# LRU gate products on high and low parts, one early weight buffer fewer, and softmax and u splits in another order

### Which function is being tuned?

```python
def mixer_sublayer(h, mem, ...):
    u = rms_norm(h, g_pre)
    z = u @ w_in
    y_a = rg_lru(causal_depthwise_conv(z[..., :D_RNN], conv_w, conv_b), w_r, b_r, w_i, b_i, lam)
    ...                                  # q, k, v, log_f of 8 heads of 128
    y_b = forgetting_attention(q, k, v, log_f)
    mem_k, mem_v = ...                   # rms_norm(mem) @ w_mem_kv
    y_c = memory_attention(mq, mem_k, mem_v)
    gates = sigmoid(z[..., OFF_GATE:...] + b_gate)
    merged = gates[0] * (y_a @ w_pa) + gates[1] * (y_b @ w_pb) + gates[2] * (y_c @ w_pc)
    return h + rms_norm(merged @ w_o, g_post)

def rg_lru(x, w_r, b_r, w_i, b_i, lam):  # 8 blocks of 128 channels
    xb = x.reshape(bsz, s, 8, 128)
    r = sigmoid(einsum('bshi,hij->bshj', xb, w_r) + b_r)
    i = sigmoid(einsum('bshi,hij->bshj', xb, w_i) + b_i)
    log_a = -8.0 * r * softplus(-lam)
    a = exp(log_a)
    gated_x = sqrt(-expm1(2.0 * log_a)) * i * x
    return associative_scan(h_t = a_t * h_(t-1) + gated_x_t)

def mlp_sublayer(h, ...):
    return h + rms_norm(square(relu(rms_norm(h) @ w_up)) @ w_down)
```

### What was edited?

The gate products of a block take the weights and the convolved input as a high part (a rounded `float32r` copy, by ScalarE) and a low part (the difference, by VectorE), in three products each instead of one f32 product. The parts lie in area `F`, so buffer 13 is no longer lent to the stream early. The first load into buffer 11 waits for the splits of `u` tiles 2 and 3 alone and is put one `pc` slot earlier; that into buffer 10 waits for tiles 0 and 1. The split of `u` tile 1 goes from ScalarE and VectorE to GpSimd. The softmax of a score tile (`probs`) becomes a step of its own, placed behind work that stood after it. Two fills have 5 and 1 identity products instead of 9 and 4.

```diff
-LATE_BUFFERS = {..., 10: NUMBER["pc", 2] + 0.5, 11: NUMBER["pc", 2] + 0.5,
+LATE_BUFFERS = {..., 10: NUMBER["pc", 2] + 0.5, 11: NUMBER["pc", 1] + 0.5,
-LENT, LENT_FROM, LENT_TO = 13, -0.5, NUMBER["gb", 1]
-BUFFER, SINCE = assign(STREAMED, {b: LENT_FROM if b == LENT else LATE_BUFFERS.get(b, FREE_AT_FIRST) for b in range(21)},
-                       {LENT: LATE_BUFFERS[LENT]})
+BUFFER, SINCE = assign(STREAMED, {b: LATE_BUFFERS.get(b, FREE_AT_FIRST) for b in range(21)})
-FILL = {"start": 16, 1: 4, 2: 4, 3: 8, "post": 2, "first_sum": 9, "turned": 4}
+FILL = {"start": 16, 1: 4, 2: 4, 3: 8, "post": 2, "first_sum": 5, "turned": 1}
 for _b in range(KD):
     STEPS += [("lru", _b)] + ...
-    STEPS += [("forget", 0)] if _b == 0 else [("lru_gates", _b - 1)]
+    STEPS += [("parts", 0), ("forget", 0)] if _b == 0 else [("lru_gates", _b - 1), ("parts", _b)]
 STEPS += [..., ("wk", 2), ("scores", 0)]
-STEPS += [("wk", 3), ("pc", 1), ("scores", 1), ("u_hl", 2), ("u_hl", 3), ("scores", 2), ("scores", 3), ("u_hl", 0)]
-STEPS += [("prob_turn", 0), ("prob_turn", 1), ("u_hl", 1), ("pc", 2), ("prob_turn", 2), ("prob_turn", 3), ("pc", 3)]
+STEPS += [("wk", 3), ("pc", 1), ("probs", 0), ("scores", 1), ("u_hl", 2), ("u_hl", 3), ("probs", 1), ("scores", 2), ("probs", 2)]
+STEPS += [("scores", 3), ("u_hl", 1), ("u_hl", 0), ("probs", 3)]
+STEPS += [("prob_turn", 0), ("prob_turn", 1), ("pc", 2), ("prob_turn", 2), ("prob_turn", 3), ("pc", 3)]
+        wri_lo = at("wri_lo", PR, [KD, 2, P], F32R)
+        wri_hi = [at(f"wri_hi{n}", F + 4 + n, [2, P], F32R) for n in range(2)]
+        xc_hi = at("xc_hi", F, [T], F32R)
+        xc_lo = at("xc_lo", F + 2, [T], F32R)
...
-                elif b in (10, 11) and USES[n] == 1:
-                    sp.wait_ge(u_hl_lo, 2)
+                elif b == 10 and USES[n] == 1:
+                    sp.wait_ge(u_hl_lo, 1)
+                    sp.wait_ge(u_hl_lo_pool, 3)
+                elif b == 11 and USES[n] == 1:
                     sp.wait_ge(u_hl_lo_pool, 2)
...
 # GpSimd
-                elif name == "u_hl" and i >= 2:
-                    pool.wait_ge(fs_done, 2)
+                elif name == "u_hl" and i >= 1:
+                    pool.wait_ge(fs_done, 4 if i == 1 else 2)
                     link(G.tensor_copy(split_rows(0, i), natural(i)))
                     G.tensor_tensor(split_rows(1, i), natural(i), split_rows(0, i).bitcast(F32), ALU.subtract)...
...
 # ScalarE
+                elif name == "parts":
+                    if i == 0:
+                        act.wait_ge(wri_landed, 16)
+                        act.wait_ge(normed, NT)
+                    else:
+                        act.wait_ge(ri_done, i)
+                    A(wri_hi[i % 2][:], wri_raw[:, i], ACT.Copy).then_inc(wri_split, 1)
+                    act.wait_ge(xc_ready, i + 1)
+                    A(xc_hi[:], xc[i % 2][:], ACT.Copy).then_inc(xc_split, 1)
-                elif name == "scores":
+                elif name == "probs":
                     act.wait_ge(fs_max, i + 1)
...
 # VectorE
+                elif name == "parts":
+                    low(wri_split, i + 1, wri_lo[:, i], wri_raw[:, i], wri_hi[i % 2][:], wri_rest)
+                    low(xc_split, i + 1, xc_lo[:], xc[i % 2][:], xc_hi[:], xc_rest)
-                elif name == "scores":
+                elif name == "probs":
                     dve.wait_ge(fs_done, i + 1)
-                elif name == "u_hl" and i < 2:
+                elif name == "u_hl" and i == 0:
...
 # TensorE
                 elif name == "lru_gates":
-                    pe.wait_ge(xc_ready, i + 1)
-                    if i == 0:
-                        pe.wait_ge(wri_landed, 16)
+                    pe.wait_ge(wri_rest, i + 1)
+                    pe.wait_ge(xc_rest, i + 1)
+                    if i == 0:
                         pe.wait_ge(soft_in, 1)
                     else:
                         pe.wait_ge(lru_gated, i)
                     for g in range(2):
-                        ins = mm(ps[:, 6 + g], wri_raw[:, i, g], xc[i % 2][:], start=True, stop=True)
+                        ins = product(ps[:, 6 + g], lambda w: (wri_hi[i % 2][:], wri_lo[:, i])[w][:, g], lambda w: (xc_hi, xc_lo)[w][:],
+                                      True, True)
                     ins.then_inc(ri_done, 1)
```

More of the change, by code:

```diff
@@ L77 @@
 FREE_AT_FIRST = -1.0
-LATE_BUFFERS = {8: NUMBER["wmv", 1] + 0.5, 9: NUMBER["wmv", 1] + 0.5, 10: NUMBER["pc", 2] + 0.5, 11: NUMBER["pc", 2] + 0.5,
+LATE_BUFFERS = {8: NUMBER["wmv", 1] + 0.5, 9: NUMBER["wmv", 1] + 0.5, 10: NUMBER["pc", 2] + 0.5, 11: NUMBER["pc", 1] + 0.5,
                 12: NUMBER["wmv", 1] + 0.5, 13: NUMBER["pc", 3] + 0.5, 14: NUMBER["pc", 3] + 0.5, 15: NUMBER["pc", 3] + 0.5,
@@ L81, with assign @@
                 18: NUMBER["pc", 3] + 0.25, 19: NUMBER["pc", 3] + 0.25, 20: NUMBER["pc", 3] + 0.5}
-LENT, LENT_FROM, LENT_TO = 13, -0.5, NUMBER["gb", 1]
-def assign(numbers, free_at, lent={}):
+def assign(numbers, free_at):
     buffer, since = {}, {}
     for n in numbers:
-        if n == LENT_TO:
-            free_at.update(lent)
         buffer[n] = min(free_at, key=lambda b: (free_at[b], b))
@@ L95, in assign @@
     return buffer, since
-BUFFER, SINCE = assign(STREAMED, {b: LENT_FROM if b == LENT else LATE_BUFFERS.get(b, FREE_AT_FIRST) for b in range(21)},
-                       {LENT: LATE_BUFFERS[LENT]})
-LATE_USE = 1 + sum(BUFFER[n] == LENT for n in BUFFER if n < LENT_TO)
+BUFFER, SINCE = assign(STREAMED, {b: LATE_BUFFERS.get(b, FREE_AT_FIRST) for b in range(21)})
 LRU_RAWS = 3
@@ L329, in build_program @@
         xc_begun, xc_ready = sem("xc_begun"), sem("xc_ready")
+        wri_split, wri_rest, xc_split, xc_rest = sem("wri_split"), sem("wri_rest"), sem("xc_split"), sem("xc_rest")
         ri_done, r_tanh, lru_gated, lru_ix = sem("ri_done"), sem("r_tanh"), sem("lru_gated"), sem("lru_ix")
@@ L432, in load @@
                     sp.wait_ge(mix_done, KD // 2)
-                elif b == LENT and USES[n] == 1:
-                    sp.wait_ge(normed, NT)
-                elif b == LENT and USES[n] == LATE_USE or b in (14, 15, 20) and USES[n] == 1:
+                elif b in (13, 14, 15, 20) and USES[n] == 1:
                     sp.wait_ge(mix_done, KD)
@@ L1319, in _ @@
                             pe.wait_ge(u_hl_lo_pool, 2)
+                        elif i == 0 and j == 0:
+                            pe.wait_ge(ft_lo, 4)
+                            pe.wait_ge(u_hl_lo, 1)
                         elif i == 0:
-                            pe.wait_ge(ft_lo, 4)
-                            pe.wait_ge(u_hl_lo, j + 1)
+                            pe.wait_ge(u_hl_lo_pool, 3)
                         ins = product(ps[:, 4 + i % 4, columns], lambda w: uT[:, w, i, j * P:(j + 1) * P],
```

### What did one profiled run look like?

How to read it: one execution, slowest core, us unless ns; L and a number is a source line. 1 busy time by engine, 2 the same in 40 slices (tenths; PEclk the granted TensorE clock), 3 DMA queues, 4 the chain that set the end, 5 groups by cost and what they waited for, 6 DMA issues and landing times.

```text
span 318.4 us, 5562 instructions; the slowest of 8 cores (312.9 to 318.4 us)
## 1 busy us (share of the span) xinstructions
PE 300.5 (94%) x2110; PEld 179.2 (56%) x2110; DVE 118.7 (37%) x211; ACT 104.6 (33%) x169; POOL 29.6 (9%) x40
## 2 busy tenths in 40 slices
PE   4789999999999999999999897999999999999993
PEld 4765645654664466756787593998646333322221
DVE  1677484596284474648042226211133100000002
ACT  3661465947628447141140335111122000000001
POOL 2030000300301103701000061000000000000000
PEclk9999999999999999999999999799999999999998
DMA  6999999999994498999999999896999999999981
GB/s 171 313 336 336 346 338 336 350 317 327 327 308 168 144 297 271 305 333 343 342 346 333 343 354 335 271 315 217 305 314 339 338 342 345 343 352 343 344 336 34
DMA packets 15114, 97.54 MB, mean 306 GB/s; under 512 B 1832, under 2 KB 2344, under 8 KB 4208
## 3 DMA queue, kind: packets, MB, share of 16 engines
q1 hardware_dynamic: 13824, 94.12, 88.0%
q10 hardware_dynamic: 1152, 2.79, 2.6%
q0 software_dynamic: 112, 0.28, 0.3%
HBM read 96.92 MB, written 0.26 MB: 305 GB/s over the span
## 4 chain that ended last, share of the span: by engine, by line
PE 61%; DMA 13%; SPq 12%; DVE 5%; ACT 4%; issue 4%; ACTq 0%; DVEq 0%
PE ps L1028 14%; SPq L439 12%; PE ps L1018 10%; DMA raw<-stream 10%; PE ps L1019 9%; PE ps L1020 9%; PE ps L1035 4%; PE ps L1264 3%; DMA u<-x_win 3%; PE ps L1236 2%; PE ps L1135 2%; PE ps L1099 2%; PE ps L1173 1%; ACT squares L551 1%; PE ps L1071 1%
## 5 line engine op out<-in xcount | busy, mean ns | idle before, releaser
L1028 PE MATMUL ps<-raw,own 128*64 128x512 f32 x160 | 37.1, 599 | 0.0
L1028 PE MATMUL ps<-raw,hidden 128*64 128x512 f32 x128 | 31.0, 605 | 0.3 <-DMA raw<-stream 0.3
L1028 PE MATMUL ps<-raw,u2T 128*64 128x512 f32 x128 | 30.8, 604 | 0.0
L839 DVE SCALAR_TENSOR_TENSOR xc<-ps,params,xc 128x511 f32<-128x511 f32 (+2 forms) x24 | 18.0, 748 | 26.1 <-ACT xc L633 24.4
L1018 PE MATMUL ps<-uT,lru_hi 128*128 128x512 f32 x64 | 25.8, 403 | 0.7 <-DVE uT L732 0.7
L1019 PE MATMUL ps<-uT,lru_hi 128*128 128x512 f32 x64 | 25.0, 390 | 0.0
L1020 PE MATMUL ps<-uT,lru_lo 128*128 128x512 f32 x64 | 25.0, 390 | 0.0
L1028 PEld LDWEIGHTS ps<-raw,own 128*64 128x64 f32 x160 | 10.3, 136 | 22.3 <-issue 22.3
L493 POOL TENSOR_TENSOR lru_x<-lru_x,lru_t 128x512 f32<-128x512 f32 x8 | 10.1, 1289 | 93.7 <-ACT lru_t L683 93.7
L1062 PE MATMUL ps<-ident 128*128 128x128 f32 x94 | 13.5, 302 | 4.6 <-POOL causal L480 4.6
L1018 PEld LDWEIGHTS ps<-uT,lru_hi 128*128 128x128 f32 x64 | 12.0, 188 | 8.7 <-issue 6.4
(11 more groups left out here) (215 smaller groups left out, 524.5 us busy)
## 6 DMA issues: line engine op xcount, KB each, us to landing
raw<-stream SPq DMA_DIRECT2D x84, 1024.0 KB, 19.7
lru_raw<-lru_w ACTq DMA_DIRECT2D x5, 512.0 KB, 10.0
u<-x_win SPq DMA_DIRECT2D x4, 512.0 KB, 8.7
lru_raw<-lru_w SPq DMA_DIRECT2D x3, 512.0 KB, 17.3
wri_raw<-w_ri SPq DMA_DIRECT2D x1, 1024.0 KB, 22.5
mem_in<-mem SPq DMA_DIRECT2D x2, 512.0 KB, 32.9
x_own_sb<-x_own POOLq DMA_DIRECT2D x1, 256.0 KB, 9.5
y<-branch SPq DMA_DIRECT2D x2, 128.0 KB, 1.8
```

Of the source, the lines that this page charges most:

```text
L839: ins = V.scalar_tensor_tensor(out=xc[b % 2][:, s:T], in0=ps[:, 4 + b % 2, 0:T - s], scalar=cols[:, CW + CONV_W - 1 - s, b:b + 1], in1=xc[ ...
L1028: ins = mm(ps[h * OWN:(h + 1) * OWN, bank], rows_k[:, kk], raw[BUFFER[n]][:, c:c + HALF], start=first and kk == 0, stop=last and kk == 1)
```

### How long did it take before?

| | |
|---|---|
| time, median of 3 (lowest to highest) | 318.6 us (317.93 to 318.68) |
| profiled execution, its own time | 319.98 us |
| its span on the slowest core | 318.4 us (cores 312.9 to 318.4) |
| PE busy | 300.5 us (94%) |
| DVE, ACT, POOL busy | 118.7, 104.6, 29.6 us |
| HBM read | 96.92 MB, 305 GB/s over the span |

### What did the forecast say?

TensorE was taken to bound the LRU stage, the weight stream to decide after the mix. Gates' 3.6 us less 1.9, plus 1.30 and 0.3, gave 3.3 us; less 0.3 for the buffer: 315.6 us, range 313.8 to 318.0.

### Faster or slower?

The edit saved 0.66% of the run time.

The changed kernel takes 0.9934 of the time of the kernel before (95% interval 0.9912 to 0.9956): 318.26 us become 316.2 us, 2.1 us less. Four of the changed kernel's eight executions, in which two cores ran at a clock of 0.91 and the time was 333.0 to 335.4 us, are left out; none of the kernel before's eight was of that kind.

The account below looks back on a forecast made before the run.

Parts of the forecast that it names:

- The gain of the gate products: LRU stage: six products of parts replace two f32 products, saving 0.45 us per block, 3.6 us for eight blocks.
- The price behind the last block: Turn of the second memory tile: VectorE has 1.0 us more ahead, TensorE arrives 0.9 us earlier; about 1.9 us given back.
- The score tile: Around score tile 1: the new order removes TensorE's 1.30 us wait for query parts behind the softmax of tile 0.
- The last softmax: Softmax of the last score tile: the new order trades one wait for another, counted as 0.3 us gained.
- The short fills: Shorter fills of identity products: they lie where the weight stream sets the pace and count nothing.
- The ninth buffer: Weight stream: losing one 1 MB load of lead, about 3 us of queue, is mostly made up; 0.3 us taken off.
- The rival: Attention stages: lost lead isn't caught up, the queue runs behind TensorE, time 320.5 us; chance of slower overall 0.08.

### Why was the prediction right in its total and wrong in several of its terms?

The prediction was 315.6 us, 3.0 us less than the 318.6 us known then, with 313.8 to 318.0 as its range and 0.82 for faster. The measured ratio of 0.9934 (0.9912 to 0.9956) makes 316.2 us out of 318.26, 2.1 us less (1.4 to 2.8). The direction and the main cause were right, and the gain was overrated by some 0.9 us.

**The main cause of the measured gain is the cheaper gate products in the LRU stage.** With these alone, and the ninth early buffer given up, the kernel took 0.9946 of the time of before (0.9917 to 0.9976); with all the rest of the change and f32 gates it took 0.9984 (0.9951 to 1.0016), which can't be told from no change. Both ran on a chip with a lower granted clock than the measured result. TensorE is never idle between the first and the last `lru` product, so each block is shorter by what the products save: the stage fell from 83.61 to 81.50 us, within 0.03 us on every core. Of these 2.1 us, 0.94 were given back right behind the stage. The end of the mix came 1.5 us earlier in the median of the cores, and so did the end of the cores' work (1.6 us): the stretches behind the mix take 101.2 us together in both kernels (sums of the medians), so what moves the mix moves the end.

**The gain of the gate products was overrated in size.** The prediction took 1.81 us for the two f32 products of a block and 1.36 us for six products of parts, 0.45 us saved. The new block takes 1.45 us, 0.36 us saved. The two figures had been read differently: the 1.81 us reach up to the start of the projection that follows and hold the step into it, which is 0.09 us longer than the steps within; the 1.36 us are six steps within a row of products and hold none. Up to the last block 2.7 us (six times 0.45) were forecast and 2.1 us came. From one product of 128 by 512 to the next, f32 takes 0.86 us (two instructions 0.43 us apart) and `float32r` 0.23 us. The Trainium skill, "FP8 and Floating Point Precision", section TensorE Precision Notes, tells that true f32 makes four passes through the array; the trace's 0.86 over 0.23, 3.8, agrees. Three products in place of one f32 product save 0.17 to 0.18 us, and two of them per block are the whole 0.36 us.

**The price behind the last block was right.** The forecast was that the operations which make the parts come ahead of the second memory tile on VectorE and take 1.0 us there. VectorE got two subtractions (0.42 and 0.68 us) ahead of the scans, and these stand ahead of the split of that tile. TensorE's wait for it grew from 0.20 to 1.40 us and the stretch behind the last `lru` product by 0.94 us. A saving of TensorE at the end of a stage is lost where the stage's other engines are the ones that hand over.

**The score tile was right.** The forecast was that the new order removes TensorE's wait of 1.30 us for the query parts, which stood behind the softmax of tile 0. The wait is gone on every core, and the stretch is 1.30 us shorter in the median.

**The last softmax was wrong, in sign.** The forecast counted a gain of 0.3 us for trading one wait for another, without a working. Where the clock stays up, the stretch to the end of the mix is 0.7 us longer (24.3 to 25.0 us). When the kernel before subtracts for `u` tile 0, GpSimd is idle, and the subtraction takes 1.23 us. Now GpSimd works on tile 1 at the same time, and it takes 2.08 us: it starts at 188.30, 0.05 us after GpSimd's cast, which ends at 189.29, and it ends 1.09 us later. Where the softmax was put first, it started at 195.03 within a GpSimd subtraction that ended at 196.42, and took 2.47 us, up to 197.50, again 1.08 us behind the end of GpSimd's. By the Trainium skill, "SBUF — State Buffer", section Who interferes with whom, a VectorE `tensor_tensor` with both inputs in SBUF contends with GpSimd's reads, and the later one waits until the first has ended; both cases agree. The subtraction was put ahead of the softmax of tile 3, and so the delay reached TensorE, as a wait of 2.48 us where the kernel before has two of 0.85 us. An estimate from these rows: with a subtraction of 1.23 us the wait would be 1.63 us, about as long as the two of before together, and the stretch 0.1 us shorter than before instead of 0.7 us longer. No run takes the split of tile 1 off GpSimd, so this rests on the rows. With the softmax put first the stretch became 0.54 us shorter again, and the ratio 0.9882 (0.984 to 0.9925), on the chip with the lower clock; the interval overlaps that of the change as it is.

**The clock was not in the forecast at all.** Behind the wait of 2.48 us, six of eight cores show it lowered (0.64 as the mean of 194 to 198 us on the slowest core, 1.00 on core 0), and there the mix ends another 1.6 us later. The kernel before has the same fall in four of eight cores, behind its two shorter waits. Order and clock together lengthen this stretch by 1.5 us in the median of the cores, more than the whole gain at score tile 1. Why the clock falls in one core and not in its neighbour with the same waits stays open.

**The short fills did more on TensorE than forecast, and nothing at the end of the work.** The forecast counted nothing for them. They bring the first MLP product 0.85 us nearer to the mix. On the same cores TensorE's last stretch, with `hidden`, is 0.85 us longer, since it waits for weight slots, 1.0 us as the median where it was 0. That the stream sets the pace there, as forecast, agrees with its DMA share of 1.00, 1.01 and 0.95 in the stretches 237 to 260, 260 to 275 and 275 to 308 us on the slowest core, and holds for six of the eight cores: the other two don't wait for slots, and their last stretch takes 46.5 us, against 46.8 us for the median of before. In the kernel before only three cores waited for slots at all, 0.4 us at most, so TensorE and the stream were nearly level there. A run with the long fills put back differed by 0.3 us in the median of four cores, too little to tell 0 from 0.9 us.

**The ninth buffer did no visible harm.** The forecast took off 0.3 us for it. Taking the early loan away alone gave 0.9989 (0.9965 to 1.0012), too wide to tell 0.3 us from nothing. The rival, that the stream falls behind and the time becomes 320.5 us, did not come true. But its ground is near: the idle time of the stream around the mix fell (4.7 to 3.2 us on the slowest cores, 3.0 to 1.3 us in the median), and TensorE waits up to 2.5 us for slots in the MLP on single cores.

So the total came nearer than its terms, and that is partly luck. 3.3 us were forecast at the end of the mix, and 1.5 us came in the median of the cores. The time goes by the slowest core: it gained 2.9 us from one profile to the other (318.4 to 315.5 us), but the profiled execution of the kernel before was 1.7 us slower than that kernel's median (319.98 against 318.26 us), that of the changed kernel 0.9 us. The 1.6 us of the median core lie within the interval of 1.4 to 2.8 us.

### What carries over to other kernels?

Where TensorE is never idle, three `float32r` products in place of one f32 product save what the timeline shows, but both sides of the sum must be read up to the same neighbour: here the step into the projection behind them was 0.09 us longer than the others in both kernels, and counting it on one side alone made 0.45 us out of 0.36. Find the point where the stage hands over to the engines that make the parts; operations that can be moved behind that point would save their price (0.94 us here; not tried). When a split is moved to GpSimd, ask which VectorE operations with both inputs in SBUF run beside it, and put the work on which TensorE waits ahead of them.

### What did the runs show of the hardware?

- A VectorE subtraction of 128 by 1024 from SBUF to SBUF took 1.23 us alone and, with the softmax behind or ahead of it, 2.08 or 2.47 us beside GpSimd, in both ending 1.1 us behind the operation of GpSimd that was running when it began. On two cores of the second kernel it began later in that operation, took 1.77 us and again ended 1.1 us behind it. In the changed kernel GpSimd's own subtraction behind it took 3.13 us instead of 2.4.
- Two f32 products of 128 by 512 took 1.71 us from start to start and six `float32r` ones 1.36 us at a clock of 1.00. The step into a product with 64 columns of weights was 0.09 us longer than the steps before it, whichever kind stood ahead; the step from `float32r` to f32 with 128 columns was not longer.
- The same code with the same waits, in one execution, showed the lowered clock behind the softmax on some cores and not on others; it fell in six, five, four and four of eight behind a wait of 2.5 us for the probabilities (four profiles, all with that order), in one of six behind one of 2.1 to 2.2 us for the turned probabilities, and in four, two and one of eight behind two waits of 0.85 us.
- The same kernel has different times in different sets of runs: the kernel before took 318.3 us in the first, and 327.9 and 330.9 us in those of the experiments, on two chips; and the changed kernel's LRU stage, which is all TensorE, took 81.5 us on every core at a clock of 1.00 and 83.1 to 86.0 us in the last set, where the clock of this stage was 0.93 on the slowest core.
